# Summing the last modulation vector in the last feed-forward stage in place of the stage before it

**Profile.** How to read it: one execution, slowest core, us unless ns; L and a number is a source line. 1 busy time by engine, 2 the same in 40 slices (tenths; PEclk the granted TensorE clock), 3 DMA queues, 4 the chain that set the end, 5 groups by cost and what they waited for, 6 DMA issues and landing times.

```text
span 2110.7 us, 32243 instructions
## 1 busy us (share of the span) xinstructions
PE 2023.9 (96%) x13718; PEld 1707.6 (81%) x13718; DVE 1396.9 (66%) x1826; ACT 676.9 (32%) x918; POOL 244.5 (12%) x286
## 2 busy tenths in 40 slices
PE   8999988887999999999999999999999999989998
PEld 7888985554888888886798888889888888868998
DVE  6887553333888599356579668738866874666565
ACT  6554421111421211245532112124211212464343
POOL 1000002321100010400121000031100104001000
PEclk9999999999999999999999999999999999999999
DMA  9646769999656565332136455435645544315674
GB/s 282 213 171 204 249 256 391 412 408 402 202 184 188 154 200 161 109 100 66 41 100 201 139 169 180 127 109 151 197 138 166 180 137 123 120 47 159 182 195 123
DMA packets 384124, 387.19 MB, mean 183 GB/s; under 512 B 18041, under 2 KB 351342, under 8 KB 371566
## 3 DMA queue, kind: packets, MB, share of 16 engines
q1 hardware_dynamic: 355438, 304.31, 44.5%
q0 software_dynamic: 27952, 79.77, 11.4%
q10 hardware_dynamic: 592, 1.05, 0.1%
HBM read 430.68 MB, written 1.05 MB: 205 GB/s over the span
## 4 chain that ended last, share of the span: by engine, by line
PE 79%; DVE 10%; DMA 7%; ACT 2%; issue 1%; POOL 1%; SPq 0%; DVEq 0%; POOLq 0%; ACTq 0%
PE B L2037 23%; PE B L2039 23%; PE B L2038 23%; DMA WB<-in_w 5%; PE B L2497 2%; DVE R L858 2%; PE B L2867 1%; DVE HF L1241 1%; PE B L2532 1%; PE B L2841 1%; DMA W<-in_w 1%; PE B L2852 1%; DVE hL L1229 1%; DVE LO0R L847 1%; DMA W<-in_w,ROWS 0%
## 5 line engine op out<-in xcount | busy, mean ns | idle before, releaser
L2037 PE MATMUL B<-hH,HI 128*128 128x512 f32 x992 | 388.3, 391 | 0.8 <-DVE LO L847 0.8
L2039 PE MATMUL B<-hH,LO 128*128 128x512 f32 x992 | 386.2, 389 | 0.0
L2038 PE MATMUL B<-hL,HI 128*128 128x512 f32 x992 | 386.0, 389 | 0.0
L935 DVE SCALAR_TENSOR_TENSOR MACC<-MADW,CS,MACC 128x1024 f32<-128x1024 f32 x224 | 277.4, 1279 | 7.9 <-DMA MADW<-in_ada_w 2.4
L1596 ACT ACTIVATE HI<-RAW 128x2048 fp32r<-128x2048 f32 (+3 forms) x112 | 181.6, 1621 | 199.7 <-PE B L2039 160.7
L1819 ACT ACTIVATE T<-B 128x512 f32<-128x512 f32 (+1 forms) x88 | 48.0, 545 | 596.3 <-PE B L2039 596.1
L847 DVE TENSOR_TENSOR LO<-RAW,HI 128x2048 fp32r<-128x2048 f32 (+3 forms) x112 | 215.0, 1920 | 16.1 <-ACT HI L1596 12.8
L2037 PEld LDWEIGHTS B<-hH,HI 128*128 128x128 f32 x992 | 186.2, 188 | 39.8 <-DVE LO L847 1.0
L2039 PEld LDWEIGHTS B<-hH,LO 128*128 128x128 f32 x992 | 186.2, 188 | 39.0
L2038 PEld LDWEIGHTS B<-hL,HI 128*128 128x128 f32 x992 | 186.3, 188 | 38.1
L1332 DVE SCALAR_TENSOR_TENSOR XC<-B,MOD,XC 128x256 f32<-128x256 f32 x136 | 60.6, 479 | 195.3 <-PE B L2039 195.1
(11 more groups left out here) (528 smaller groups left out, 4735.5 us busy)
## 6 DMA issues: line engine op xcount, KB each, us to landing
MADW<-in_ada_w POOLq DMA_DIRECT2D x128, 512.0 KB, 3.7
RAW<-in_ffn_w_gu SPq DMA_DIRECT2D x120, 512.0 KB, 5.1
W<-in_w SPq DMA_DIRECT2D x31, 1024.0 KB, 10.8
WB<-in_w SPq DMA_DIRECT2D x28, 1024.0 KB
WA<-in_w SPq DMA_DIRECT2D x17, 1024.0 KB, 10.4
RAW<-in_ffn_w_down SPq DMA_DIRECT2D x36, 384.0 KB, 3.7
RAW<-in_ffn_w_down SPq DMA_DIRECT2D x36, 320.0 KB, 4.2
WAHEAD<-in_w SPq DMA_DIRECT2D x11, 1024.0 KB, 14.7
```

The source lines that it names most:

```text
L935: ins = V.scalar_tensor_tensor(MACC[:, v, :], MADW[n % 2][:], c, MACC[:, v, :], ALU.mult, ALU.add)
L2037: mm(o, wh, xh, start=first, stop=False, **more)
L2038: mm(o, wh, xl, start=False, stop=False, **more)
L2039: return mm(o, wl, xh, start=False, stop=last, **more)
```

**Starting point.**

| what | before |
|---|---|
| median of three runs | 2112.32 us (2111.98 to 2114.6) |
| span of the profiled execution | 2110.7 us |
| PE busy | 2023.9 us (96%) |
| DVE busy | 1396.9 us (66%) |
| ACT busy | 676.9 us (32%) |
| POOL busy | 244.5 us (12%) |
| chain that ended last | PE 79%, DVE 10%, DMA 7% |

**Task.**

```python
mx = jnp.split(jax.nn.silu(c) @ ada_w[layer] + ada_b[layer], N_MOD, axis=-1)
mc = jnp.split((jax.nn.silu(c_ctx) @ ada_w[layer] + ada_b[layer])[None, :], N_MOD, axis=-1)
x = x + 0.5 * mx[2][:, None] * swiglu(modulate(rms_norm(x), mx[0], mx[1]), ffn1_w_gu[layer], ffn1_w_down[layer])
...   # the same for ctx, then the mixers
x = x + 0.5 * mx[8][:, None] * swiglu(modulate(rms_norm(x), mx[6], mx[7]), ffn2_w_gu[layer], ffn2_w_down[layer])
```

**Patch.** The third stage sums four vectors instead of five; the units of its second half in iterations 5 to 8 are gone, and the turn in iteration 10. The last stage sums one vector in its first half, one unit in each of iterations 1 to 8, with the turn at the beginning of iteration 9. GpSimd loads the pooling table after the fourth vector, and the first two slices of the moved vector once the pooling products of the second layer are done, since table and slices share their space.

```diff
-PLAN_FROM = (0, 6, 11, 16)
+PLAN_FROM = (0, 6, 11, 15, 16)
 FIVE_SUMS_AT = {(0, 5): 0, (0, 9): 1, (1, 0): 2, (1, 5): 3, (1, 9): 4}
-SUMS_AT = (SIX_SUMS_AT, FIVE_SUMS_AT, FIVE_SUMS_AT)
+FOUR_SUMS_AT = {at: g for at, g in FIVE_SUMS_AT.items() if g < 4}
+ONE_SUM_AT = {(0, 8): 0}
+SUMS_AT = (SIX_SUMS_AT, FIVE_SUMS_AT, FOUR_SUMS_AT, ONE_SUM_AT)
 TURN_AT = [{(h, j + 1): g for (h, j), g in at.items()} for at in SUMS_AT]
...
-UNITS_AT = (SIX_UNITS, FIVE_UNITS, FIVE_UNITS)
+FOUR_UNITS = {at: units for at, units in FIVE_UNITS.items() if units[0] < 4 * KT}
+ONE_UNITS = {(0, j): [j - 1] for j in range(1, KT + 1)}
+UNITS_AT = (SIX_UNITS, FIVE_UNITS, FOUR_UNITS, ONE_UNITS)
...
-            mod_weights(units[2], len(MOD_PLAN) * KT)
-            pool_tables(len(MOD_PLAN) * KT)
+            mod_weights(units[2], units[3])
+            pool_tables(units[3])
             after_ffn(2)
+            pool.wait_ge(E["pool_done"], 4)
+            mod_weights(units[3], units[3] + 2)
             even_squares(1)
+            mod_weights(units[3] + 2, units[4])
...
-                    ffn(l, 8, S)
+                    ffn(l, 8, S, 3)
...
-            ffn(S, False)
+            ffn(S, False, 3)
```

**Effect.** Change in run time: +0.71%.

| | before | after |
|---|---|---|
| median of the runs made together | 2113.74 us (2111.98 to 2114.6, 5 runs) | 2128.21 us (2126.64 to 2130.57, 5 runs) |
| ratio, 95% interval | | 1.0071 [1.0059, 1.0083] |
| span of the profiled execution | 2110.7 us | 2124.9 us |

The change costs 2128.21 - 2113.74 = 14.5 us; +8.3 us had been forecast. The profiled executions differ by 14.2 us.

A forecast was written before the change was run, and what follows sets the result against it. TensorE was taken to set the last stage's pace, narrowly; VectorE's moved sums, transpose and reduction would hold it at the turn from about 1967.2 to 1975.5, +8.3 us kept to the end: 2120.6 us, range 2117.5 to 2123.5.

The forecast's parts named there:

- The vector's eight loads: Third to last stage: eight loads named among what moves, with no time given for them.
- The third stage, where VectorE had room for the sums: Third stage: VectorE still waited 2.18 us for TensorE after a split and two units, so removal gives back nothing.
- VectorE's iteration in the last stage: Last stage: 1.13 + 2.20 + 2.53 + 0.05 = 5.91 us with one unit, 0.47 us longer than TensorE's.
- the forecast's 1975.4: Last stage, iteration eight: time at which the vector is summed, after split, sums, transpose and reduction.
- TensorE was to stand still at the turn: Last stage, next iteration's start: TensorE, issuing in order, free at about 1967.2, waits until 1975.5.
- Later work was to keep the delay to the end: After the turn: later work is tied to TensorE's own progress and keeps the delay, +8.3 us in sum.
- The load, copy and split at the down projection's begin: Down projection's begin, rival: these finish during the delay, the rest fits the room, time stays 2113 us; within 0.2% 0.06.

**Why the prediction was wrong.**

The forecast was +8.3 us, all of it in the last stage; measured were +14.5 us. The main cause of the loss is VectorE's work in the last stage. The moved sums overfill its iterations, and the transpose and the reduction stand right before the turn (the few products by which TensorE turns the sum into columns), so that TensorE waits 6.8 us for the sum and then runs at half clock for a while: 8.8 us in the profile (from the last norm's reciprocal to the end, 2124.9 - 1917.13 = 207.8 us, against 2110.7 - 1911.67 = 199.0 us; in two more profiles of the kernel before 199.0 and 200.0 us, so the stage itself scatters by 1.0 us). With the vector summed for x alone, half of VectorE's added work and the same loads, the kernel took 2121.1 us instead of 2128.2. The second cause is the first two loads of the moved vector, which delay the copies of the keys (KSWAP) that attention waits for: with these loads issued after the copies, the copies landed in 2.3 us again and the kernel took 2123.3 us. With both edits it took 2116.4 us, against 2114.2 us for the kernel before.

- **The vector's eight loads were listed among what moves and put at nothing, without a reason. This is the step that failed most.** In the third stage such loads ran beside TensorE's products at no cost: its iterations took 10.88 us with them and take 10.88 us without. In their new place the first two are issued 0.4 us before the first of two 128 KB copies that TensorE waits for; these landed in 4.5 to 6.0 us instead of 2.3. The wait of 3.5 us, and the slow clock after it, cost 4.9 us, most of the 6.2 us by which the forecast fell short. The diff says where GpSimd issues them (after the pooling products of the second layer), and the forecast has no term for the stretch from there to attention. The trace of the kernel before had a sign of it: in the first layer, where two such loads follow the pooling products too, the copies took 4.2 to 4.5 us (a weight load was under way as well). No product waited for them, as the first that needs them starts 7.5 us after their issue; in the second layer it starts after 3.0 us.
- **The third stage, where VectorE had room for the sums, gives back nothing by their removal: right within half a microsecond.** From the norm ahead of the third stage to the norm behind it it took 1797.93 - 1432.75 = 365.2 us instead of 1798.84 - 1433.24 = 365.6, the turn having left; VectorE only waited longer, 6.8 us in place of 2.2.
- **With one unit of the sums VectorE's iteration in the last stage was to take 5.91 us: a little too long.** It measured 1970.06 - 1964.34 = 5.72 us from split to split, since two accumulations followed by the multiply took 2.39 us and not half of four, 2.53, plus handing over. The lag over TensorE's 5.44 us was 0.28 us per iteration instead of 0.47, and stayed, added up, inside the 2.03 us that VectorE had waited for TensorE in each iteration, so that TensorE lost nothing before the turn. The sum was ready 62.3 us after the last norm's reciprocal, and not 63.7 as the forecast's 1975.4 means.
- **TensorE was to stand still at the turn until the sum is ready: right, and it is the largest single cost.** 8.3 us had been expected, 6.8 us came.
- **What follows the wait was left out.** After 6.8 us without work the granted clock was 0.50, the next products started every 0.21 us instead of 0.113 (48 products in 5.44 us), and that cost 1.5 us by the profile: with 56 unused products filling the wait, the clock stayed at 1.00, VectorE's next multiply came 1.5 us sooner after the turn, and the kernel took 2125.9 us instead of 2128.2 (the intervals of the two ratios overlap). The wait that was 1.5 us too long in the forecast and the slow clock that was missing from it nearly cancel, so that the last stage's 8.8 us lies near the forecast of 8.3 by luck.
- **Later work was to keep the delay to the end: right.** The load, copy and split at the down projection's begin (a wait of 3.3 us before, 3.2 us after) hang on TensorE's own progress and took nothing up.

**What to carry to other kernels.**

When work moves, price every engine's part at the new place, the loads too: a bulk load that is free beside products is not free beside a small copy that the next stage soon waits for. Look in the trace of before for a place where the same load already runs beside such a copy. An engine with room on average has room only per iteration, and a burst (here 4.6 us of transpose and reduction) should end well before the in-order reader asks for it; price also the slow clock that TensorE showed here after such waits.

**What the runs showed that was not expected.**

Work added to TensorE did not slow the kernel: with 56 products of no use during a wait of 6.8 us the median fell by 2.3 us (2128.21 to 2125.93 us; the intervals of the two ratios overlap), and the trace has the next multiply 1.5 us sooner. And two profiles of the same kernel differed by 1.5 us in one place where the granted clock differed: of three executions of the kernel before, one ran the first products of the second mixers at 0.76 on average over 7 us and two at 1.00.
